# Unnormalised compressed queries, an eps row through the sum, and sums in the rotary bank with four bank pairs

**Trace summary.** One profiled execution on the slowest core, in us unless ns is written; L12 is line 12 of the kernel. 1 busy time (PEld: TensorE's weight loads), 2 busy tenths in 40 slices (PEclk: granted clock), 3 DMA queues, 4 the chain that ended last, 5 costly groups with the idle time before them and its releaser, 6 DMA issues.

```text
span 2908.9 us, 59463 instructions; the slowest of 8 cores (2887.5 to 2908.9 us)
## 1 busy us (share of the span) xinstructions
PE 2542.1 (87%) x19769; PEld 1236.8 (43%) x19901; DVE 1964.6 (68%) x1768; ACT 1715.8 (59%) x1923; POOL 398.5 (14%) x356
## 2 busy tenths in 40 slices
PE   4887668999999999999999999289499998999989
PEld 1433234453544546354454633034244444444434
DVE  4443477998999989899998989345111156744971
ACT  4555556898888889898898989122011113421430
POOL 1110230000000000000000000323232223421430
PEclk9999889999999999999999999689799999999999
DMA  9651121010000001000000130300543134665655
GB/s 197 127 111 33 24 64 30 5 28 1 22 11 13 20 4 27 3 22 11 13 20 3 27 61 1 130 11 1 87 39 34 15 102 51 73 104 94 72 70 118
DMA packets 134143, 136.92 MB, mean 47 GB/s; under 512 B 42720, under 2 KB 105312, under 8 KB 133472
## 3 DMA queue, kind: packets, MB, share of 16 engines
q0 software_dynamic: 91200, 69.51, 17.8%
q1 hardware_dynamic: 42656, 63.59, 8.0%
HBM read 161.67 MB, written 8.39 MB: 58 GB/s over the span
## 4 chain that ended last, share of the span: by engine, by line
PE 74%; DVE 8%; issue 6%; ACT 5%; DMA 4%; POOL 2%; DVEq 0%; ACTq 0%; POOLq 0%; SPq 0%
PE psum L321 28%; PE psum L692 8%; PE psum L696 6%; PE psum L694 6%; PE psum L719 6%; PE psum L710 6%; ACT big L972 5%; PE psum L963 5%; DVE big L1237 4%; DVE big L1228 3%; DMA big<-wup 2%; PE psum L737 1%; PE psum L749 1%; POOL big L1640 1%; DMA big<-xq 1%
## 5 line engine op out<-in xcount | busy, mean ns | idle before, releaser
L972 ACT ACTIVATE big<-psum,big 128x1024 bf16<-128x1024 f32 (+2 forms) x1171 | 1264.8, 1097 | 428.8 <-PE psum L321 299.9
L1237 DVE TENSOR_TENSOR big<-big 128x2048 f32<-128x2048 bf16 (+6 forms) x589 | 1239.1, 2108 | 112.1 <-ACT big L972 74.5
L321 PE MATMUL psum<-big 128*128 128x512 bf16 (+4 forms) x5539 | 1065.9, 344 | 269.8 <-ACT big L972 77.3
L321 PEld LDWEIGHTS psum<-big 128*128 128x128 bf16 x5657 | 469.2, 99 | 815.5 <-issue 357.1
L972 ACT ACTIVATE big<-psum 128x512 bf16<-128x512 f32 (+5 forms) x506 | 309.1, 641 | 455.8 <-PE psum L321 409.1
L1228 DVE SCALAR_TENSOR_TENSOR big<-psum,big 128x1023 f32<-128x1023 f32 (+6 forms) x438 | 354.2, 835 | 122.8 <-PE psum L321 76.4
L692 PE MATMUL psum<-big 64*128 64x512 bf16 x1024 | 383.5, 375 | 54.9 <-ACT big L972 27.7
L693 PE MATMUL psum<-big 64*128 64x512 bf16 x1024 | 388.8, 380 | 0.0
L695 PE MATMUL psum<-big 64*128 64x512 bf16 x1024 | 385.0, 376 | 0.0
L697 PE MATMUL psum<-big 64*128 64x512 bf16 x1024 | 385.0, 376 | 0.0
L696 PE MATMUL psum<-big 64*128 64x512 bf16 x1024 | 384.2, 375 | 0.0
(11 more groups left out here) (96 smaller groups left out, 2084.4 us busy)
## 6 DMA issues: line engine op xcount, KB each, us to landing
big<-wup POOLq DMA_DIRECT2D x44, 512.0 KB, 6.2
big<-big SPq DMA_DIRECT2D x288, 64.0 KB, 2.0
big<-xkv POOLq DMA_DIRECT2D x16, 1024.0 KB, 10.0
big<-xq SPq DMA_DIRECT2D x8, 2048.0 KB, 13.2
big<-wdn POOLq DMA_DIRECT2D x16, 704.0 KB, 9.4
big<-big SPq DMA_DIRECT2D x80, 128.0 KB, 2.4
out<-big SPq DMA_DIRECT2D x16, 512.0 KB, 8.0
big<-wC POOLq DMA_DIRECT2D x8, 512.0 KB, 18.5
```

The source lines that it names most:

```text
L321: inst = e.matmul(out, lhsT=l, rhs=rh, start=(i == 0), stop=(i == len(pairs) - 1))
L972: return e.activation(out=out, in_=in_, func=func, **kw)
L1237: return e.tensor_tensor(out=out, in0=in0, in1=in1, op=op)
```

**Old kernel.**

| what | us |
|---|---|
| median of 3 runs (lowest, highest) | 2911.7 (2907.69, 2912.84) |
| the profiled execution | 2910.43 |
| its span, core 6, the slowest | 2908.9 |
| spans of the other cores | 2887.5 to 2901.1 |
| mean granted TensorE clock of the cores | 0.964 to 0.967 |
| PE, DVE, ACT, POOL busy in the span | 2542.1, 1964.6, 1715.8, 398.5 |

**Task.**

```python
def rms_norm(x, g):
    y = x * lax.rsqrt(jnp.mean(x * x, axis=-1, keepdims=True) + EPS)
    return y * g
...
q = (rms_norm(c_q, q_norm_g) @ w_uq).reshape(B, S, N_HEADS, QK_DIM)
q = rms_norm(q, q_head_g)
q = jnp.concatenate([q[..., :QK_NOPE], apply_rope(q[..., QK_NOPE:], cos, sin)], axis=-1)
```

**Modification.**

- The compressed queries stay unnormalised: part x gain only (`cq_out`, tensor_scalar), each of the three as soon as it is squared, with semaphores that count thirds. `cq_mean`, `cq_rstd` and `cq_norm` go.
- The eps that the norm of the heads then needs is a row F per token: 192 EPS x E (`cq_eps_1`) plus EPS/2 x the sum of squares (`cq_eps_2`), kept in bf16. It enters each head's sum of squares by one more matmul, of one row of ones (K = 1) with the row F, in place of the bias in Ln.
- The sums go into the rotary bank of the item itself, behind the rotation that reads it. So banks 6 and 7 become a fourth pair, and the squares' buffer gets a third copy.
- The order: PE makes both parts of item i and then the sum of item i-2; squares and rotations run two items ahead instead of one; `q_final` follows one item behind instead of two. The last tile's sum (`cq_sum(4)`) moves behind item 0.

```diff
--- before.py
+++ after.py
@@ -182,7 +182,8 @@
     cqn = k3(cqn, 3)
     qsq = [k3(sqx[:, i * 1536:(i + 1) * 1536], 3) for i in range(2)]
-    qrc = rx
+    Et = rx
+    Fb = scr[:, 0:1026].bitcast(BF16)[:, 0:NQ]
     Tq = cosP
@@ -192,7 +193,7 @@
     lnv = [mem.alloc(512, F32, "sl") for _ in range(2)]
     rstd = [mem.alloc(512, F32, "sl") for _ in range(4)]
-    qsb = [k3(mem.alloc(2 * 512, BF16, "sl"), 2) for _ in range(2)]
+    qsb = [k3(mem.alloc(2 * 512, BF16, "sl"), 2) for _ in range(3)]
     qu = [mem.alloc(512, F32, "sl") for _ in range(4)]
     qw = [mem.alloc(512, F32, "sl") for _ in range(4)]
@@ -289,7 +290,8 @@
     a_kh, a_kq, a_red = [sem("a_" + n) for n in ("kh", "kq", "red")]
-    b_xh, b_cq, b_sqc, b_ssc, b_wv, b_ln, b_rc, b_cqn = [sem("b_" + n) for n in ("xh", "cq", "sqc", "ssc", "wv", "ln", "rc", "cqn")]
+    b_xh, b_ssc, b_F, b_Et = [sem("b_" + n) for n in ("xh", "ssc", "F", "Et")]
+    b_cq, b_sqc, b_cqn = [sem("b_" + n) for n in ("cq", "sqc", "cqn")]
     q_mm, q_sq, q_ss, q_u, q_ln, q_rs, q_n, q_add, q_fin = [sem("q_" + n) for n in ("mm", "sq", "ss", "u", "ln", "rs", "n", "add", "fin")]
     d_q = [(d_sw[0], 256), (d_sw[1], 256), (d_T[0], 512), (d_T[1], 512)]
@@ -349,7 +351,7 @@
     PAIRS = [(0, 1), (2, 3), (4,)]
     CQ = (4, 0, 1, 2, 3)
-    PQ = (4, 0, 2)
+    PQ = (4, 6, 0, 2)
     QI = 1 + 4 * H
@@ -561,22 +563,22 @@
                 e.wait_ge(a_kq, 8 * 15 + 7)
                 e.wait_ge(a_kq, 8 * 15 + 8)
-            if p >= 2:
-                e.wait_ge(b_cqn, p - 1)
-            inst = None
             for c in range(3):
-                inst = chain(e, PB[4 * (p % 2) + c][:, 0:n], [(wA[:, k, c * 128:(c + 1) * 128], x3[:, k, :]) for k in range(8)])
-            inst.then_inc(b_cq, 1)
+                if p >= 2:
+                    e.wait_ge(b_cqn, 3 * (p - 2) + c + 1)
+                chain(e, PB[4 * (p % 2) + c][:, 0:n], [(wA[:, k, c * 128:(c + 1) * 128], x3[:, k, :]) for k in range(8)]).then_inc(b_cq, 1)
         def cq_sum(p):
             n = QTILES[CQ[p]][1]
-            e.wait_ge(b_sqc, p + 1)
+            e.wait_ge(b_sqc, 3 * p + 3)
+            if p >= 2:
+                e.wait_ge(b_F, p - 1)
             chain(e, PB[3 if p % 2 == 0 else 7][:, 0:n], [(ones, qsq[p % 2][:, c, 0:n]) for c in range(3)]).then_inc(b_ssc, 1)
         def q_part(i, r):
             j, h, d0, n = q_item(i)
-            b = PQ[i % 3] + r
+            b = PQ[i % 4] + r
             if i == 0:
                 for h in range(H):
@@ -584,11 +586,16 @@
         def q_ones(i):
-            n = q_item(i)[3]
-            e.wait_ge(q_sq, i + 1)
-            if i >= 2:
-                e.wait_ge(q_ln, i - 1)
-            chain(e, PB[6 + i % 2][:, 0:n], [(ones, qsb[i % 2][:, 0, 0:n]), (onesh, qsb[i % 2][:, 1, 0:n])]).then_inc(q_ss, 1)
+            j, h, d0, n = q_item(i)
+            pb = PB[PQ[i % 4] + 1]
+            e.wait_ge(q_u, i + 1)
+            e.wait_ge(b_F, j % 4 + 2 if i else 1)
+            e.matmul(pb[:, 0:n], lhsT=ones, rhs=qsb[i % 3][:, 0, 0:n], start=True, stop=False)
+            e.matmul(pb[:, 0:n], lhsT=onesh, rhs=qsb[i % 3][:, 1, 0:n], start=False, stop=False)
+            f = Fb[0:1, d0:d0 + n] if i else Fb[0:1, 2048:2050].unsqueeze(1).to_broadcast([1, H, 2])
+            o = pb[:, 0:n] if i else pb[:, 0:n].rearrange("p (h t) -> p h t", h=H)
+            e.matmul(o, lhsT=ones[0:1, :], rhs=f, start=False, stop=True).then_inc(q_ss, 1)
         e.wait_ge(a_wv, 16)
@@ -604,18 +611,24 @@
         cq(4)
         cq_sum(3)
-        cq_sum(4)
         e.wait_ge(d_wuq, 48)
-        e.wait_ge(b_cqn, 4)
         for i in range(QI):
+            if i == 0:
+                e.wait_ge(b_cqn, 12)
             if i == 1:
-                e.wait_ge(b_cqn, 5)
-            if i >= 3:
-                e.wait_ge(q_n, i - 2)
+                cq_sum(4)
+                e.wait_ge(b_F, 4)
+            if i == 2:
+                e.wait_ge(b_cqn, 15)
+            if i == 3:
+                e.wait_ge(b_F, 5)
+            if i >= 4:
+                e.wait_ge(q_n, i - 3)
             q_part(i, 0)
-            if i >= 1:
-                q_ones(i - 1)
             q_part(i, 1).then_inc(q_mm, 1)
+            if i >= 2:
+                q_ones(i - 2)
+        q_ones(QI - 2)
         q_ones(QI - 1)
         phase_end(e, 1)
@@ -1036,32 +1049,13 @@
         head_squares(15, range(8))
-        def cq_squares(p):
+        for p in range(5):
             n = QTILES[CQ[p]][1]
-            e.wait_ge(b_cq, p + 1)
-            if p >= 2:
-                e.wait_ge(b_ssc, p - 1)
-            inst = None
             for c in range(3):
-                inst = act(qsq[p % 2][:, c, 0:n], PB[4 * (p % 2) + c][:, 0:n], AF.Square)
-            inst.then_inc(b_sqc, 1)
-        def cq_rstd(p):
-            n = QTILES[CQ[p]][1]
-            w = wv[:, 0:n]
-            e.wait_ge(b_wv, p + 1)
-            act(w, w, AF.Ln).then_inc(b_ln, 1)
-            e.wait_ge(b_ln, p + 1)
-            if p >= 2:
-                e.wait_ge(b_cqn, p - 1)
-            act(qrc[p % 2][:, 0:n], w, AF.Exp, scale=-0.5).then_inc(b_rc, 1)
-        cq_squares(0)
-        cq_squares(1)
-        for p in range(5):
-            cq_rstd(p)
-            if p + 2 < 5:
-                cq_squares(p + 2)
+                e.wait_ge(b_cq, 3 * p + c + 1)
+                if p >= 2 and c == 0:
+                    e.wait_ge(b_ssc, p - 1)
+                act(qsq[p % 2][:, c, 0:n], PB[4 * (p % 2) + c][:, 0:n], AF.Square).then_inc(b_sqc, 1)
         e.wait_ge(a_nrm, 16)
         act(rstdk, rstdk, AF.Ln, scale=1.0 / 192.0, bias=epsc).then_inc(a_ln, 1)
@@ -1069,25 +1063,26 @@
         def q_squares(i):
             n = q_item(i)[3]
-            b = PQ[i % 3]
+            b = PQ[i % 4]
             e.wait_ge(q_mm, i + 1)
-            if i >= 2:
-                e.wait_ge(q_ss, i - 1)
-            act(qsb[i % 2][:, :, 0:n], k3(psum[:, b * 512:(b + 2) * 512], 2)[:, :, 0:n], AF.Square).then_inc(q_sq, 1)
+            if i >= 3:
+                e.wait_ge(q_ss, i - 2)
+            act(qsb[i % 3][:, :, 0:n], k3(psum[:, b * 512:(b + 2) * 512], 2)[:, :, 0:n], AF.Square).then_inc(q_sq, 1)
         def q_rstd(i):
             n = q_item(i)[3]
             e.wait_ge(q_ss, i + 1)
-            act(lnv[i % 2][:, 0:n], PB[6 + i % 2][:, 0:n], AF.Ln, scale=1.0 / 192, bias=epsc).then_inc(q_ln, 1)
+            act(lnv[i % 2][:, 0:n], PB[PQ[i % 4] + 1][:, 0:n], AF.Ln, scale=1.0 / 192).then_inc(q_ln, 1)
             e.wait_ge(q_ln, i + 1)
             if i >= 4:
         q_squares(0)
+        q_squares(1)
         for i in range(QI):
-            if i + 1 < QI:
-                q_squares(i + 1)
+            if i + 2 < QI:
+                q_squares(i + 2)
             q_rstd(i)
         phase_end(e, 1)
@@ -1331,36 +1326,44 @@
         k_norms(14)
-        def cq_mean(p):
+        def cq_out(p):
+            d0, n, _ = QTILES[CQ[p]]
+            for c in range(3):
+                e.wait_ge(b_sqc, 3 * p + c + 1)
+                ts(cqn[:, c, d0:d0 + n], PB[4 * (p % 2) + c][:, 0:n], col("qng", c), None, ALU.mult).then_inc(b_cqn, 1)
+        def cq_eps_1(p):
             _, E = own(CQ[p])
             n = QTILES[CQ[p]][1]
+            if p == 0:
+                e.wait_ge(a_E, 16)
+            if p >= 2:
+                e.wait_ge(b_F, p - 1)
+            ts(Et[p % 2][:, 0:n], E[:, 0:n], 192 * EPS, None, ALU.mult).then_inc(b_Et, 1)
+        def cq_eps_2(p):
+            d0, n, _ = QTILES[CQ[p]]
+            if p == 0:
+                e.wait_ge(a_rt, 16)
+            e.wait_ge(b_Et, p + 1)
             e.wait_ge(b_ssc, p + 1)
-            if p == 0:
-                e.wait_ge(a_rc, 16)
-                e.wait_ge(a_E, 16)
-            if p >= 1:
-                e.wait_ge(b_rc, p)
-            stt(wv[:, 0:n], PB[3 if p % 2 == 0 else 7][:, 0:n], 1.0 / 384, E[:, 0:n], ALU.mult, ALU.add).then_inc(b_wv, 1)
-        def cq_norm(p):
-            d0, n, _ = QTILES[CQ[p]]
-            e.wait_ge(b_rc, p + 1)
-            inst = None
-            for c in range(3):
-                inst = stt(cqn[:, c, d0:d0 + n], PB[4 * (p % 2) + c][:, 0:n], col("qng", c), qrc[p % 2][:, 0:n])
-            inst.then_inc(b_cqn, 1)
-        cq_mean(0)
+            stt(Fb[:, d0:d0 + n], PB[3 if p % 2 == 0 else 7][:, 0:n], 0.5 * EPS, Et[p % 2][:, 0:n], ALU.mult, ALU.add).then_inc(b_F, 1)
+        cq_out(0)
         k_norms(15)
-        cq_norm(0)
+        cq_eps_1(0)
         for p in range(1, 5):
-            cq_mean(p)
-            cq_norm(p)
+            cq_out(p)
+            cq_eps_1(p)
+            cq_eps_2(p - 1)
+        cq_eps_2(4)
         def q_rot(i):
             j, h, d0, n = q_item(i)
-            pb = PB[PQ[i % 3] + 1]
+            pb = PB[PQ[i % 4] + 1]
             e.wait_ge(q_sq, i + 1)
             if i >= 4:
@@ -1371,7 +1374,7 @@
         def q_scale(i):
             j, h, d0, n = q_item(i)
-            pb = PB[PQ[i % 3]]
+            pb = PB[PQ[i % 4]]
             e.wait_ge(q_rs, i + 1)
             if i == 0:
```

(10 more changed lines are left out.)

**Predicted.** Gaps and slow clock in the cq stage and a ring of waits in the q stage were taken as bounds; 27.9 us up to Exp(1), 8.5 to Exp(32) and 1.4 in the tail give 37.8 less: 2873 us, range 2862 to 2889.

**Effect.** Change in run time: -1.2%.

The changed kernel takes 2874.0 us (median of 4 runs, 2870.4 to 2877.7) against 2910.6 before: the ratio of the runs is 0.9875, 95% interval 0.9858 to 0.9892. That is 36.6 us less; 2873 was forecast. In some executions of any of these kernels the cores of a die show a lower granted clock and take some per cent longer; every time and ratio here is of executions without that.

| core 6, us | before | forecast | after |
|---|---|---|---|
| first wide tile | 272.29 | 272.29 | 272.18 |
| Exp of item 1 | 331.62 | 303.7 | 303.11 |
| Exp of item 2 | 334.29 | 306.0 | 305.28 |
| Exp of item 30 | 410.38 | 375.7 | 375.19 |
| Exp of item 32 | 414.77 | 378.4 | 378.17 |

A forecast was written before the change was run, and what follows sets the result against it.

The forecast's parts named there:

- The cq stage: Compressed queries: tiles run densely without gaps, PE the bound; 27.9 us gained up to Exp of item 1.
- The ring: q stage: closed chain of waits through DVE, PE and ACT; 4.98 us for two items, 2.49 each.
- The DVE's term: q stage: the DVE needs 0.66 + 0.74 + 0.75 = 2.15 us per item, less than 2.49.
- The one-row matmul: q stage sums: 0.216 us plus 0.09 for each of two switches, inside the slack of 0.27; costs nothing.
- The tail: End of q stage: Exp(32) at 378.4, last DVE operations end at 381.3; 1.4 us gained.
- The total: Whole program: 37.8 us less, nothing changed behind the barrier; 2873 us.
- A: q stage: the ring is not shortened, period 2.70, 6.5 us more: 2879; chance 0.08.
- E: q stage: clock at half throughout, 35 us more against 29.3 won elsewhere: 2916; chance 0.01.
- B: q stage: ACT is the bound at 2.27 us per item: 2866; chance 0.06.
- D: cq stage: the next tile still waits for the last; 2878 with small stalls, 2895 with whole old gaps; chance 0.05.
- C: cq stage: the clock does not stay up; 8.1 us more (2881) or 2.7 us more (2875); chance 0.07.
- the second form of C: Only the first items, behind item 0's narrow matmuls, run at half clock: 13 matmuls, 2.7 us more, 2875.

The follow-up runs named there:

- pool_gate: Changed kernel with one wait more: GpSimd's add of item i starts only behind the DVE's product of item i-2; ratio 0.9869 to the kernel before.
- rot_first: Changed kernel with PE making each item's rotary part first, released by the Ln of item i-4; 2869.6 us, ratio 0.9847 to the kernel before.
- both edits: Changed kernel with GpSimd's add behind the DVE's product of item i-2 and PE's rotary part first; 2863.4 us, again 2863.9.

**Why the prediction was right, step by step, and where not.**

- **The cq stage** was right in mechanism and size: 27.9 us forecast up to Exp of item 1, 28.4 measured (59.33 before, 30.93 after). The tiles run densely, the copies and squares of thirds lie under them, and the gaps of 4.6 us and the half clock went together.
- **The ring** was right: 28 rounds of 2.49 were forecast, 28 of 2.497 measured; it also gave the place of the sums its price, and the shorter period came without the fourth pair. But two of the steps behind 2.49 missed and cancelled, so that the agreement within 0.01 us is luck. Ln, whose lost bias tile I took at nothing, with 0.02 us an item as the most, is 0.09 shorter, which is 0.045 an item: the ring is 2.445, and 2.456 when bared by the gate.
- **The DVE's term failed.** The step "0.66 + 0.74 + 0.75 = 2.15 us per item, less than 2.49" took the product at its old length. It is 1.14 us, the DVE works 73.4 of 75.1 us, and rot_first shows it as a bound of its own at 2.47. It put 0.04 us an item on top of the ring, what Ln had taken off. I moved rotations and products in the round and asked only who waits for whom, not what runs at the same time as them. A row of before had a hint: the last three products take 2.68 us together, the first of them 1.47 (416.43 to 417.90), beside an add that ends at 417.35. The Trainium skill, page GPSIMD Engine Reference, section 1. Specifications, says that GpSimd shares its SBUF interfaces with VectorE, and that this contends with DVE instructions that have two inputs in SBUF; the product has two, rotation and scaling one, and the trace agrees (1.14 us against 0.68; 0.74 as before). The Trainium skill, page SBUF — State Buffer, section Terms, has the loser fully blocked for the other's whole instruction; the ends 0.55 us behind each add bear it out.
- **The one-row matmul** was right: 0.09 a switch forecast from the 64-row matmuls, 0.10 measured, hidden behind both parts. By the tail of a matmul a switch would have cost 0.16, more than the rows show.
- **The tail** failed: from Exp of item 30 to the end 5.6 us were forecast (375.7 to 381.3), 7.4 came (375.19 to 382.56). Exp of item 32 comes 1.72 us behind that of 31 instead of 1.35, since its sum is late (it waits for its rotation on the DVE and starts at 376.42), and the last products run at up to 1.46 us beside the adds. That is the overestimate of the whole and more (37.8 forecast, 36.4 on core 6).
- **The total**, 2873 against 2874.0, is closer than the parts. Behind the barrier the cores differ by 18 to 20 us in either kernel, and the slowest is core 6 before and core 3 after. On core 6 itself the span fell by 42.3 us: 36.4 in the two stages, and 5.8 behind them, which the change does not explain.
- **Rivals.** A (period 2.70) and E (half clock) did not come. B, ACT as the bound, is not the changed kernel's, but it is where both edits lead (2.183). D did not come. C came on one core: core 3, the slowest in the profile, starts its first wide tile at half clock, in its windows

```profile
273.50:276.50 3.00, 2.99 (x9) 1.11 (x10) 0.74 (x6) 0.00 (x0) 0.00 (x0) 0.57 0.00 0
276.50:280.00 3.50, 3.50 (x16) 1.54 (x15) 1.14 (x2) 1.19 (x2) 0.00 (x0) 0.88 0.03 5
```

and needs 112.2 us for both stages where the others need 110.4 to 110.6. From 270.00 to 273.50, at the end of the key stage, this core's granted clock is still 1.00, and it falls only when the dense tile has begun at 273.51. Cores 2, 4, 5 and 7 have such a fall too, but some 8 us ahead of the tile and so outside the two stages, and cores 0, 1 and 6 have none. Ahead of each lie the short matmuls of the key stage with waits for ACT; that they bring the clock down is likely, not shown. The half clock costs core 3 1.7 us, and in other runs it meets other cores (core 6 of pool_gate). So the second form of C, with its 2.7 us, came in part, and on one core.

**What to carry to other kernels.**

A loop over several engines has several rings of waits and, besides, each engine's own load: write down all of them with their periods, as two may lie within 0.02 us of each other, and then no single edit shows what it is worth. When an order is changed, look not only at who waits for whom but at which DVE operations with two SBUF inputs now fall on GpSimd's work; a wait that keeps them apart can be worth more than the overlap. A normalisation that a later one divides out again can leave the path altogether, if its eps term goes where there is slack.

**What was not expected of the hardware.**

- A DVE product with two SBUF inputs does not share with GpSimd's add but waits it out: 0.68 us alone, up to 1.57 on core 6 beside an add of 1.26, ending 0.55 behind it.
- An Ln without its bias tile is 0.09 us shorter (0.591 against 0.682 for 512 columns from PSUM). The Trainium skill, page ScalarE: Activation LUTs, section What ACT_TABLE_LOAD costs, gives about 93 ns for each such operand, and the trace agrees: looked up ahead, it would have put the ring at 2.445.
- Seven of the eight cores ran the 26 us of dense matmuls of the cq stage 0.216 us apart at a granted clock of 1.00; core 3 had half of it at the start.
- A tensor_scalar from PSUM with a column as its scalar took 0.75 us at 512 columns, where the earlier trace rows had 0.69 with constants. The bf16 result is not the reason: `cq_eps_2`, with a constant and a bf16 result, took 0.685. It was hidden.
